# Rotary embedding in a two-layer decoder trunk: swap the halves of a head with ScalarE copies out of PSUM instead of DMA

### What is the reference?

```python
def rope(t, positions):
    half = HEAD_DIM // 2                      # HEAD_DIM = 64
    freqs = ROPE_THETA ** (-jnp.arange(half, dtype=jnp.float32) / half)
    ang = positions.astype(jnp.float32)[..., None] * freqs
    cos = jnp.cos(ang)[:, :, None, :]
    sin = jnp.sin(ang)[:, :, None, :]
    t1, t2 = tf[..., :half], tf[..., half:]
    return jnp.concatenate([t1 * cos - t2 * sin, t1 * sin + t2 * cos], axis=-1)

def build_shared_kv(x, positions, kv_norm, w_kv):
    kv = rms_norm(x, kv_norm) @ w_kv
    k = rope(kv[..., :MAIN_W]...)             # 12 heads of 64
    v = kv[..., MAIN_W:]...

def dilated_mixer(zq, positions, shared):     # groups (128,1), (512,4), (2048,16)
    q = rope(zq...)
    for g, (win, d) in enumerate(DIL_PATTERNS):
        o, l = dilated_group_attn(q[:, :, g], kk, vv, d, win // d)   # l: log of the softmax sum
    alpha = softmax over the groups' l
    return o * alpha, head groups side by side
```

### Which lines change?

The projection is no longer copied whole by ScalarE and turned by DMA. VectorE multiplies it by COS straight from PSUM into T[0] at the start of the following job. ScalarE then copies it from PSUM to T[1] in four quarters of 32 partitions, with neighbouring quarters exchanged, one quarter after each of the first four attention steps. VectorE does the SIN multiply and the addition together, at one step, instead of at three steps in a row. The places where rows of values and of log sums are transposed also change: the rows are done at the first hook behind the step that asks for them, where before they waited for the hook just ahead of the next step; value rows come with the third and fifth step of a job, before with the second and fourth; the second half of the log sums comes one step later. The rows of the last value tile both fall in the second job of the output projection.

```diff
@@ (which semaphore frees the PSUM buffer of a job)
-        _s, _k = ("qk_out", 1) if _job.i < NMT else ("v_scaled", 1)
+        _s, _k = ("swapped", 4) if _job.i < NMT else ("v_scaled", 1)
@@
-        VALUES = ((1, 1), (3, 0))
         def rows_after(a):
-            return [(slot_ended(a, 3 + 2 * r), r) for r in range(2) if slot_ended(a, 3 + 2 * r)]
+            return [(slot_ended(a, 3 + 3 * r), r) for r in range(2) if slot_ended(a, 3 + 3 * r)]
@@ TensorE, projection jobs
                             step()
-                            if s and i == 0 and places.index(k) in (1, 3):
-                                rows_due.append((v_rows, s - 1, places.index(k) // 2))
-                        elif k + 1 in places:
+                            if s and i == 0 and places.index(k) in (2, 4):
+                                rows_due.append((v_rows, s - 1, places.index(k) // 3))
+                        else:
                             rows_now()
@@ TensorE, output projection
-                    def hook(k, places=HOOKS[j], m=m + KT * h):
+                    def hook(k, places=HOOKS[j], first=(h, m) == (0, 1)):
                         if k in places:
                             step()
-                            if (m, places.index(k)) in VALUES:
-                                rows_due.append((v_rows, 5, VALUES.index((m, places.index(k)))))
-                        elif k + 1 in places or m == KT - 1 and k > places[-1]:
+                            if first and places.index(k) in (0, 2):
+                                rows_due.append((v_rows, 5, places.index(k) // 2))
+                        else:
                             rows_now()
@@ ScalarE
-            def raw_out(j, n):
-                act.wait_ge(mm_done, j + 1)
-                if n:
-                    act.wait_ge(roped, n)
-                A(T[0], PS[j % 2][:, :], ACT.Copy, scale=-SCALE if JOBS[j].name == "in" else 1.0).then_inc(qk_out, 1)
+            def swap_quarter(j, i):
+                r, q = 32 * i, 32 * (i ^ 1)
+                A(T[1][r:r + 32, :], PS[j % 2][q:q + 32, :], ACT.Copy,
+                  scale=-SCALE if JOBS[j].name == "in" else 1.0).then_inc(swapped, 1)
@@
                 if n and i != 2:
-                    raw_out(prev, 2 * s + i)
+                    act.wait_ge(cos_part, 2 * s + i + 1)
                 for q in range(todo):
                     step()
-                    if n and n % 3 == 0 and q in (1, 3):
-                        value_rows(n // 3 - 1, q // 2)
+                    if n and n % 3 == 0 and q in (2, 4):
+                        value_rows(n // 3 - 1, q // 3)
@@
+                    if n and i != 2 and q < 4:
+                        swap_quarter(prev, q)
@@
-                        if h == 0 and (m, q) in VALUES:
-                            value_rows(5, VALUES.index((m, q)))
+                        if (h, m) == (0, 1) and q in (0, 2):
+                            value_rows(5, q // 2)
@@ VectorE
-                        if slot_ended(a, 2 + 2 * r):
-                            log_sums(slot_ended(a, 2 + 2 * r), r)
+                        if slot_ended(a, 2 + 3 * r):
+                            log_sums(slot_ended(a, 2 + 3 * r), r)
@@
-            def rotate(n, dst, g, part):
-                if part < 2:
-                    dve.wait_ge(turned, 64 * (n + 1))
-                    link(V.tensor_tensor(T[part], T[part], (COS, SIN)[part][:, :], ALU.mult))
-                    return
+            def rotate(n, dst, g):
+                dve.wait_ge(swapped, 4 * (n + 1))
+                link(V.tensor_tensor(T[1], T[1], SIN[:, :], ALU.mult))
+                dve.wait_ge(cos_part, n + 1)
@@
-                    if i == 2:
-                        dve.wait_ge(mm_done, prev + 1)
+                    dve.wait_ge(mm_done, prev + 1)
+                    if i == 0:
+                        V.tensor_tensor(T[0], PS[prev % 2][:, :], COS[:, :], ALU.mult).then_inc(cos_part, 1)
+                    elif i == 1:
+                        V.scalar_tensor_tensor(out=T[0], in0=PS[prev % 2][:, :], scalar=-SCALE, in1=COS[:, :],
+                                               op0=ALU.mult, op1=ALU.mult).then_inc(cos_part, 1)
+                    else:
@@
-                    if n and i == 1 and 2 <= q <= 4:
-                        rotate(2 * s + 1, QF[:, t, :], g, q - 2)
-                    if n and i == 0 and 3 <= q <= 5:
-                        rotate(2 * s, KF[s % 2][:, :], g, q - 3)
+                    if n and i == 1 and q == 4:
+                        rotate(2 * s + 1, QF[:, t, :], g)
+                    if n and i == 0 and q == 5:
+                        rotate(2 * s, KF[s % 2][:, :], g)
@@ SyncE
-            for n in range(1, 18):
-                if (n - 1) % 3 != 2:
-                    sp.wait_ge(qk_out, 2 * ((n - 1) // 3) + (n - 1) % 3 + 1)
-                    for q in range(4):
-                        sp.dma_start(T[1][32 * q:32 * (q + 1), :], T[0][32 * (q ^ 1):32 * ((q ^ 1) + 1), :])                             .then_inc(turned, 16)
-                loads_to(first_stage_job + n + 4 if n < 16 else J[("out", 1, 2 * n - 30, (0, 0))])
             loads_to(J[("out", 1, 0, (1, 0))])
```

More of the change, by code:

```diff
@@ L275 @@
     elif _job.name == "kv":
-        _s, _k = ("qk_out", 1) if _job.i < NMT else ("v_scaled", 1)
+        _s, _k = ("swapped", 4) if _job.i < NMT else ("v_scaled", 1)
     elif _job.name == "in":
-        _s, _k = ("q_scaled", 1) if _job.i >= NMT else (("in_scaled", 1) if _job.l == 0 else ("qk_out", 1))
+        _s, _k = ("q_scaled", 1) if _job.i >= NMT else (("in_scaled", 1) if _job.l == 0 else ("swapped", 4))
     elif _job.name == "pool":
@@ L539, in build @@
         ang_ready, trig_done, trig_moved = sem("ang_ready"), sem("trig_done"), sem("trig_moved")
-        turned = sem("turned")
+        cos_part = sem("cos_part")
         roped = sem("roped")
@@ L559, in build @@
         dve_own, pool_own = sem("dve_own"), sem("pool_own")
-        named = {"mem_scaled": sem("mem_scaled"), "qk_out": sem("qk_out"), "v_scaled": sem("v_scaled"),
+        named = {"mem_scaled": sem("mem_scaled"), "swapped": sem("swapped"), "v_scaled": sem("v_scaled"),
                  "q_scaled": sem("q_scaled"), "in_scaled": sem("in_scaled"),
@@ L564, in build @@
                  **{s: sem(s) for s in PRODUCT_READ}}
-        mem_scaled, qk_out, v_scaled, q_scaled, in_scaled, ypool_done, y_first, y_part, silu_done, \
+        mem_scaled, swapped, v_scaled, q_scaled, in_scaled, ypool_done, y_first, y_part, silu_done, \
             gate_out, prod_done, p1_done, u2_done, c11_done, u3_done, v2_done, c21_done, c12_done = named.values()
```

### What did one profiled run look like?

How to read it: one execution, slowest core, us unless ns; L and a number is a source line. 1 busy time by engine, 2 the same in 40 slices (tenths; PEclk the granted TensorE clock), 3 DMA queues, 4 the chain that set the end, 5 groups by cost and what they waited for, 6 DMA issues and landing times. The chain is left out here.

```text
span 2059.9 us, 24990 instructions
## 1 busy us (share of the span) xinstructions
PE 1996.1 (97%) x9458; PEld 1600.9 (78%) x9458; DVE 1427.7 (69%) x1840; ACT 893.0 (43%) x1477; POOL 335.0 (16%) x188
## 2 busy tenths in 40 slices
PE   7997999999999999999999998999999999999997
PEld 6775888888888878888777775677788888888886
DVE  6567676566888875666445457577789998875665
ACT  6445353455555344343444455747422222235341
POOL 3643000121211000000000015120134333300001
PEclk9998999999999999999999999999999999999998
DMA  4228841365578777666222222142256654476644
GB/s 174 102 72 314 273 146 41 123 237 209 211 292 306 291 278 249 208 220 242 82 82 83 82 67 58 42 153 100 87 190 235 219 184 171 169 294 245 221 154 153
DMA packets 122198, 363.62 MB, mean 177 GB/s; under 512 B 11616, under 2 KB 13024, under 8 KB 116832
## 3 DMA queue, kind: packets, MB, share of 16 engines
q1 hardware_dynamic: 105616, 331.89, 45.7%
q10 hardware_dynamic: 16464, 30.15, 4.2%
HBM read 241.28 MB, written 114.43 MB: 173 GB/s over the span
## 5 line engine op out<-in xcount | busy, mean ns | idle before, releaser
L1010 PE MATMUL PS<-RP,DH 128*128 128x512 f32 x616 | 240.8, 391 | 3.5 <-DVE RP L2264 3.5
L1011 PE MATMUL PS<-RP,DH 128*128 128x512 f32 x616 | 239.8, 389 | 0.0
L1012 PE MATMUL PS<-RP,DL 128*128 128x512 f32 x616 | 239.7, 389 | 0.0
L992 PE MATMUL PS<-BHT,SH 128*128 128x512 f32 x576 | 224.1, 389 | 0.0
L993 PE MATMUL PS<-BLT,SH 128*128 128x512 f32 x576 | 224.1, 389 | 0.0
L994 PE MATMUL PS<-BHT,SL 128*128 128x512 f32 x576 | 224.1, 389 | 0.0
L992 PE MATMUL PS<-BH,SH 128*128 128x512 f32 x432 | 168.2, 389 | 0.6 <-DVE SL L2165 0.6
L994 PE MATMUL PS<-BH,SL 128*128 128x512 f32 x432 | 168.1, 389 | 0.0
L993 PE MATMUL PS<-BL,SH 128*128 128x512 f32 x432 | 168.1, 389 | 0.0
L1010 PEld LDWEIGHTS PS<-RP,DH 128*128 128x128 f32 x616 | 115.6, 188 | 29.2 <-DVE RP L2264 5.3
L1137 ACT ACTIVATE DH<-DR 128x1408 fp32r<-128x1408 f32 x56 | 77.2, 1379 | 132.9 <-DMA DR<-s_keep 85.2
(11 more groups left out here) (331 smaller groups left out, 4611.1 us busy)
## 6 DMA issues: line engine op xcount, KB each, us to landing
SR<-in_wst SPq DMA_DIRECT2D x36, 1024.0 KB, 4.9
ZS<-in_wdn SPq DMA_DIRECT2D x32, 704.0 KB, 5.7
s_keep<-ZS SPq DMA_DIRECT2D x32, 704.0 KB, 4.7
DR<-s_keep SPq DMA_DIRECT2D x32, 704.0 KB, 5.3
inner<-TP SPq DMA_DIRECT2D x36, 512.0 KB, 4.3
WR<-in_w SPq DMA_DIRECT2D x35, 512.0 KB, 5.7
DR<-in_wdn SPq DMA_DIRECT2D x24, 704.0 KB, 5.4
RR<-t_keep SPq DMA_DIRECT2D x16, 1024.0 KB, 5.2
```

Source lines behind the costliest of these rows:

```text
L992: MM(BANK[bank], SH[b][:, w, c], BH[t][:, k, :], start=(k == 0), stop=False)
L1010: MM(bank, wh[:, i, :], rh, start=(i == 0), stop=False)
L1011: MM(bank, wh[:, i, :], rl, start=False, stop=False)
L1012: ins = MM(bank, wl[:, i, :], rh, start=False, stop=(i == KD - 1))
```

### What were the times without the change?

| | before |
|---|---|
| time, median of 3 runs | 2065.8 us (2061.72 to 2066.74) |
| profiled execution, its own time | 2061.72 us |
| its span in the profile | 2059.9 us |
| TensorE busy | 1996.1 us (97%) |
| VectorE busy | 1427.7 us (69%) |
| ScalarE busy | 893.0 us (43%) |
| GpSimd busy | 335.0 us (16%) |
| mean granted TensorE clock | 0.989 |
| the 18 projection jobs with attention between them | about 985 to 1272 us |

### What happened to the run time?

Change in run time: +1.2%.

The changed kernel takes 2091.36 us (median of four runs, 2087.17 to 2092.1) against 2066.27 us before: ratio 1.0119, 95% interval 1.0097 to 1.0142, or 25 us slower. Its profiled execution took 2087.22 us, with a span of 2085.4 us.

What follows compares the result with a forecast made beforehand. The prediction took TensorE as the limit where the change acts. Its terms, 4 + 10 + 1.5 - 5, came to about +10 us, so it forecast 2075 us, with a range of 2063 to 2090 us.

Steps and rivals of the forecast that it cites:

- TensorE is the limit, and the DMAs vanish behind it: From 1080 to 1125 us TensorE is busy 44.91 of 45 us; removing four DMA copies per tile frees no TensorE time.
- Slower, by 10 us: Whole kernel: about +10 us, 2075 us; chances 0.58 slower, 0.32 same, 0.1 faster.
- Value and log-sum rows at their new places cost about 4 us, 0 to 0.5 us a call: At the first hook after a step, rows wait for ScalarE to empty the shared PSUM tile: about 4 us over 24 calls.
- Log-sum rows behind a table load wait about 3 us for ScalarE's chain of load, exponentials, quarter and eviction: 10 us for four tiles: Where a log and two table loads stand ahead, ScalarE's chain is some 3 us behind: 2 to 3 us each, 10 us.
- The 37 us of more copying: On ScalarE, four quarter copies replace one: 3.1 us more per tile, 37 us in twelve tiles, fitting its idle half on average.
- VectorE's three operations in a row cost 0.3 us in five jobs: Before a job's first step ScalarE waits for VectorE's SIN multiply, addition and next COS multiply: 0.3 us in five jobs, 1.5 us.
- The stalls near 1250 and 1275 us give back 5 us: There and just after, the new log-sum order and fewer VectorE pieces between steps may give back about 5 us.

### Why was the prediction wrong?

The main cause is the step behind which rows of values and log sums are transposed. All transposes go through one PSUM bank, PTR, which ScalarE must empty in between. In the projection jobs the kernel before put these rows behind the second, fourth or sixth attention step, where TensorE has eight to twelve projection matmuls and the next step's scores and value products to do before it wants the bank again. The changed kernel puts the value rows, and the second half of the log sums, behind the first, third or fifth step, where six projection matmuls lie between the transposes of one step and those of the next. Writing the rows and evicting them takes about 1.2 us (0.60 and 0.60 us), and TensorE stands still for part of it. Moving only these steps in the kernel before, with the DMA rotation untouched, cost 13.8 us (ratio 1.0067); moving steps and hook cost 17.3 us by itself, where the whole change cost 24.6 us by its ratio (25 us by the medians); putting both back in the changed kernel left 8.9 us. That the steps cost this is shown by these runs; how they do it is read from the traces and was not varied by itself.

- *TensorE is the limit, and the DMAs vanish behind it.* Right. Before, no wait of it is put down to the DMAs, and VectorE waited 0.4 us for one. Their going gained nothing that shows.
- *Slower, by 10 us.* The direction was right, the size was not: 25 us, and 2091.36 us lies just over the range that ended at 2090.
- *Value and log-sum rows at their new places cost about 4 us, 0 to 0.5 us a call.* This is the step that failed. I reckoned only how long a row waits for the eviction in front of it. That part is 3.1 us when the hook alone was moved. I missed the wait behind the row: the next transposes need the row's own eviction. With only the steps moved, they started 0.13 to 0.15 us after the end of that eviction behind all 17 moved groups of rows; in the kernel before, 14 of the 17 had 0.55 to 2.17 us to spare. In each of the first two tiles the value rows move the distance between the traces by 0.8 us (-0.44, +0.32 and +0.93 us in the first). By the times the moved steps cost 13.8 us. Of the 14.39 us that this trace shows, 4.98 are another wait that I left out: log-sum rows at the head of job 18 wait 3.69 us, as the eviction in front of them stands behind a copy that waits for VectorE.
- *Log-sum rows behind a table load wait about 3 us for ScalarE's chain of load, exponentials, quarter and eviction: 10 us for four tiles.* Such waits are there, and their sum is near. The step pairs with these rows in jobs 9, 12, 15 and 17 moved the traces apart by 3.68, 1.70, 1.44 and 4.68 us, of which the new hook alone gives 0.92, 0.46, 0.92 and 1.45. This is the sequence in job 9 of the kernel after:

```profile
1118.16 1.28 ACT L1249 ACT_TABLE_LOAD   x1
...
1120.50 1.02 ACT L1675 ACTIVATE TP<-PS 32x1024 f32<-32x1024 f32 x1
...
1121.54 0.28 ACT L1243 ACTIVATE PT<-PTR 128x128 f32<-128x128 f32 x1
...
1121.92 0.63 PE L853 MATMUL PTR<-CN,LX 128*128 128x128 f32 x4 [2.79 <-issue]
```

  But I charged it to the quarters, and by the times they are worth little: 3.1 us with the rows at the old places, 1.9 at the new, which is within the error. A single copy in their place left the kernel 22.7 us slower than before. The 37 us of more copying went into ScalarE's idle half.
- *VectorE's three operations in a row cost 0.3 us in five jobs.* That is what the first jobs show (0.26 and 0.23 us), but the rest of the change, with a single copy and the old places, cost 5.8 us in all, most of it from job 12 on. How much of that is the COS multiply at the head and how much the joined operations was not separated.
- *The stalls near 1250 and 1275 us give back 5 us.* They did not. The log-sum rows there waited 3.85 us at 1267.86 us instead of 2.14 us for the like rows at 1255.96 us, and the clock fell further (0.85 and 0.87 from 1265 to 1300 and to 1340 us, 0.93 and 0.93 over nearly the same work before). Of all variants, only the kernel before with the hook alone moved (-1.34 us from job 17 to the second job of the output projection) and the changed kernel with the old places (-0.41 us) gained anything there.

### What carries over to other kernels?

When several uses share one PSUM bank, a new use of it costs twice: it waits for the eviction ahead of it, and the next user waits for its own. Count from the bank's filling to the end of its eviction, here 1.2 us for four transposes, and place the new use where the filling engine has at least that much other work before it wants the bank again. Look also at what stands ahead of the eviction in the evicting engine's program order. On an engine that is half idle, 37 us of more work in pieces of 1 us cost 2 to 3 us, which is within the error; rows of transposes one step later cost 14.

### What did the runs show of the hardware?

Two multiplies of VectorE with 128 columns each took 4.62 us together, where they take 0.48 us elsewhere, while GpSimd ran three operations of 1024 columns. In the kernel after (timeline, VectorE and GpSimd):

```profile
1257.64 7.06 POOL L2748 TENSOR_TENSOR OF<-OF,QF 128x1024 f32<-128x1024 f32 x3
...
1257.83 4.62 DVE L1958 TENSOR_SCALAR PR<-PR,RL 128x128 f32<-128x128 f32 x2
```

The Trainium skill, "SBUF — State Buffer", section "Who interferes with whom", says that `tensor_scalar` can take the port pair that VectorE shares with GpSimd, and that whoever comes second is blocked for the other's whole instruction; the trace agrees: a GpSimd operation lasts about 2.35 us here (7.06 / 3) and each multiply about 2.3. It happens in both kernels near this place: in the kernel before, two multiplies with 256 columns each took 2.73 us together at 1247.34 us, where they take 0.62 us elsewhere. It may be one reason why small moves of the steps in jobs 16 to 18 change the distance by several us either way; no run tested that.
